# Eight pairs of up rows moved from the seam to the stage of the dense product, in a two-layer block on one core

## The chip, the core and the metric

The kernel runs on one NeuronCore of a Trainium2 chip. Its engines are TensorE (PE in the profile, with PEld for its weight loads), VectorE (DVE), ScalarE (ACT), GpSimd (POOL) and SyncE (SP, which here only issues transfers); 16 DMA engines move data between HBM and the core's SBUF. The metric is the device time of one execution in microseconds (us), less is better. All arithmetic is float32.

## The reference, cut to what matters

Two transformer-like layers run over 256 tokens of width 2048. The change lies in the last part of the first layer, a retrieval of single-neuron experts. For every token and each of 8 heads, 16 of 16384 experts are chosen, 128 in all; the token's output is the weighted sum of the 128 rows of the table `peer_up` that belong to them:

```python
top_s, pos = lax.top_k(cand, PEER_TOPK)
idx = jnp.take_along_axis(cand_idx, pos, axis=-1)
gate = jax.nn.softmax(top_s, axis=-1)
...
u_sel = jnp.take(expert_down, ib, axis=0)
act = jnp.einsum('tkd,td->tk', u_sel.astype(jnp.float32), hb.astype(jnp.float32))
w = gb * jax.nn.gelu(act, approximate=False)
v_sel = jnp.take(expert_up, ib, axis=0)
return jnp.einsum('tk,tkd->td', w, v_sel.astype(jnp.float32))
```

The result is added to the residual stream x, which the second layer multiplies by its large matrices.

## The kernel before, in words

**How the tokens lie.** The 256 tokens are two tiles of 128, one token to a partition; X holds x. "Row (h, n)" below means: for one tile and head (h counts both, 0 to 15), the n-th chosen expert of each of the 128 tokens. There are 256 such rows for the down table and 256 for the up table.

**Two ways for the up table.** Its 2048 columns are cut at 1152 (`LEFT`). The *left* part is gathered: POOL issues one indirect transfer for each of the 256 rows, 128 pieces of 1152 numbers (`load_up`, lines 2267 to 2284, issued at 2282). A row that has landed is used in one of two ways. Either PE multiplies it by a diagonal matrix of the weights, which ScalarE makes (`spread_weight`, line 2309), and sums rows in PSUM (`sum_up`, line 2325, three products with two weight passes each); DVE later adds the three banks to X (`add_sums`, line 2335). Or DVE multiplies it by the weights and adds it to X itself (`add_up`, line 2291). The *right* part (896 columns) isn't gathered: the weights of each token are spread into two dense matrices of 16384 experts by 128 tokens, and PE multiplies these with the whole right part, which SP loads in 128 pieces of 128 experts (`load_dense`, line 2412; `dense_rows`, line 2426, products at 2423; each step i uses one piece for both tiles).

**How the matrices are made.** Four tokens form a group, 64 groups in all. For each, DVE marks the expert's coordinates in 128 columns (`mark_group`, one comparison at line 2378 and four at 2383), PE multiplies the marks (`spread_group`, line 2393), ScalarE copies the product out of PSUM (`take_group`, line 2401). The first 29 groups run beside the last down rows.

**The seam.** The last 35 groups (29 to 63) run after the down rows, in a loop that PE, ACT and DVE each have (lines 3515, 3326, 3435); between the groups stand *pairs* of up rows: of each pair PE sums one and DVE adds the other. `up_rows_in_order` (line 209) lists all 256 rows: 64 early ones, which PE sums; then 32 pairs of which the first `MIDDLE_PAIRS` have a row that PE sums; then 128 rows that DVE adds. Two pairs go ahead of the loop (`READY_PAIRS`), three beside groups 29 to 31, and the rest beside groups 32 to 63, as `middle_pair` (line 259) says: in the kernel before, one beside each odd group. After the loop DVE adds the sums of the third PSUM group (`add_sums(2)`), and PE starts the dense product once all groups are copied and these sums are read.

**Beside the dense product** DVE adds the rows that are left (line 3440), 150 of them before the change; after the hundredth and the hundred and tenth some small work for the next layer's tables stands in between. All rows from the 65th on share five places in SBUF ("third" in `up_place`, line 230), used in turn: POOL may load row m when row m - 5 has been summed or added. The pieces of the right part have five places as well (`dense_place`).

**The way out.** Behind step 120 of the dense product, and behind the next three, PE turns a quarter of X for the second layer (`x_turned_pe`, line 2461, products at 794). The first turn waits for all added rows but the last one, the second for the last:

```python
t, q = TURN_ORDER[j]
if j < 4:
    pe.wait_ge(ups_added, len(ADDED) - NT + t + 1)
```

The last four steps run bank by bank, and the second layer's first product (line 771) follows. SP issues two of its weight pieces behind dense load 112 and the others behind dense load 127 and the row before the last.

Of the kernel before, what the change touches and what calls it, by code (L numbers as in the profile page):

```python
# [195 lines left out]
TILE_GROUPS = P // GROUP  # L196
# [5 lines left out]
SUM_GROUPS = (0, 1, 2)  # L202


MIDDLE_PAIRS = 21
READY_PAIRS = 2


def up_rows_in_order():
# [3 lines left out]
    for i, (up, other) in enumerate(zip(summed, added)):  # L213
        ups += [up + (2 if i < MIDDLE_PAIRS else None,), other + (None,)]
    for first, second in ((8, 10), (9, 11), (12, 14), (13, 15)):
# [7 lines left out]
EARLY_UPS = 2 * 2 * TOPK  # L223
MIDDLE = EARLY_UPS + 2 * MIDDLE_PAIRS
LATE_DENSE = 123
# [33 lines left out]
def middle_pair(g):  # L259

    if g < TILE_GROUPS:
        return READY_PAIRS + g - FIRST_FREE_GROUP if g >= FIRST_FREE_GROUP else None
    return READY_PAIRS + TILE_GROUPS - FIRST_FREE_GROUP + (g - TILE_GROUPS) // 2 if g % 2 else None


def group_of(h, n):

    g = (h - LAST_OF_TILE[0]) * TOPK + n - GROUP_SLOT
    return g if 0 <= g and h < ROW_HEADS - 1 else None
# [7 lines left out]
FIRST_FREE_GROUP = group_of(ROW_HEADS - 2, TOPK - 1) + 1  # L277
# [152 lines left out]
def program(nc, I, out, table, stream, wide, narrow, latent, early, matrices, up_left, up_right):  # L430
    ctx = ExitStack()
    with ctx:
# [2836 lines left out]
        def _(act):  # L3269
# [56 lines left out]
            for g in range(FIRST_FREE_GROUP, GROUPS):  # L3326
                if g == TILE_GROUPS:
                    take_weights(act, 1)
                if middle_pair(g) is not None:
                    spread_weight(act, EARLY_UPS + 2 * middle_pair(g))  # L3330
                take_group(act, g)
# [45 lines left out]
        def _(dve):  # L3377
# [57 lines left out]
            for g in range(FIRST_FREE_GROUP, GROUPS):  # L3435
                mark_group(dve, g)
                if middle_pair(g) is not None:
                    add_up(dve, EARLY_UPS + 2 * middle_pair(g) + 1)
# [157 lines left out]
```

## Time and profile before

| what | value |
|---|---|
| median of 3 runs | 3555.2 us (3554.14 to 3556.41) |
| the profiled execution: time | 3551.64 us |
| its span in the trace | 3549.8 us |
| PE busy | 3034.7 us (85%) |
| DVE busy | 2046.7 us (58%) |
| ACT busy | 1315.5 us (37%) |
| POOL busy | 2330.2 us (66%) |
| read from HBM | 868.38 MB, 245 GB/s over the span |
| mean granted clock of PE | 0.937 of full speed |

Every duration of the trace is from the one profiled execution; its span starts at the first instruction. The stages of this case lie between 1613 us (the last down row) and 2105 us (the first product of the second layer). Busy time of an engine includes no waiting; the time at which a matmul ends is modelled, so two neighbours can overlap in the list.

### The profile page before, as it was taken

The page shows a single profiled execution, that of the slowest core. Times are in us where ns is not written, and L with a number is a line of the kernel's source. Part 1 is how long each engine was busy: PE and PEld are TensorE (multiplying, and loading weights), DVE is VectorE, ACT ScalarE, POOL GpSimd, SP SyncE. Part 2 cuts the span into 40 slices and gives each one's busy share as a digit, 9 for nine tenths or more (in the row PEclk, how much of TensorE's full clock was granted, in tenths as well). Part 3 has the DMA queues.
Part 4 walks back from the last instruction along what each step waited for, and adds up shares of the span by engine and source line. Part 5 has one row for each costly group of instructions (what it writes and reads, how often), then busy time and mean ns, then how long its engine had stood idle before and what let it go on. Part 6 is the DMA issues. An engine that isn't in the chain of part 4 may idle for free.

```text
span 3549.8 us, 39445 instructions
## 1 busy us (share of the span) xinstructions
PE 3034.7 (85%) x13828; PEld 2302.1 (65%) x13828; DVE 2046.7 (58%) x3039; ACT 1315.5 (37%) x1926; POOL 2330.2 (66%) x1216
## 2 busy tenths in 40 slices
PE   9999999995534411268999999999999999999998
PEld 7888878884212200145555558888888888888887
DVE  8998165229999999988765632222322223435444
ACT  6777576442100000023100014444444444545553
POOL 2021667876687787765545518788788778878665
PEclk9999999997777755699999999999999999999999
DMA  7455544668999999997999965555555555555445
GB/s 232 135 150 145 172 143 159 212 204 351 361 411 418 420 420 393 420 366 266 339 408 407 408 233 176 173 173 173 166 178 172 170 167 175 174 184 180 148 144 171
DMA packets 251358, 878.28 MB, mean 247 GB/s; under 512 B 30241, under 2 KB 33441, under 8 KB 217377
## 3 DMA queue, kind: packets, MB, share of 16 engines
q1 hardware_dynamic: 171424, 450.75, 39.6%
q0 software_dynamic: 76288, 421.30, 29.9%
q10 hardware_dynamic: 3456, 3.77, 0.3%
q8 instruction: 111, 1.82, 0.2%
q14 instruction: 79, 0.64, 0.1%
HBM read 868.38 MB, written 2.10 MB: 245 GB/s over the span
## 4 chain that ended last, share of the span: by engine, by line
PE 71%; DVE 12%; POOL 8%; DMA 3%; issue 3%; DVEq 2%; ACT 1%; ACTq 0%; SPq 0%; POOLq 0%
PE products L771 42%; PE products L2423 10%; POOL arena L2231 7%; PE products L1642 7%; DVE arena L2241 4%; PE products L2325 2%; DMA arena<-peer_down_in,arena 2%; PE products L2393 1%; PE products L1312 1%; DVE arena L2383 1%; PE products L2983 1%; PE products L1418 1%; PE products L2945 1%; PE products L1335 1%; DVE weights_low L730 1%
## 5 line engine op out<-in xcount | busy, mean ns | idle before, releaser
L730 POOL TENSOR_TENSOR weights_low<-arena,weights_high 128x1024 fp32r<-128x1024 f32 x484 | 1188.3, 2463 | 402.7 <-ACT weights_high L718 388.7
L718 ACT ACTIVATE weights_high<-arena 128x1024 fp32r<-128x1024 f32 x588 | 621.3, 1059 | 967.6 <-PE products L771 845.8
L771 PE MATMUL products<-weights_high,input_high 128*128 128x512 f32 x2352 | 952.1, 405 | 14.8 <-DVE weights_low L730 13.1
L771 PE MATMUL products<-weights_low,input_high 128*128 128x512 f32 x2352 | 920.8, 391 | 0.0
L771 PE MATMUL products<-weights_high,input_low 128*128 128x512 f32 x2352 | 918.6, 391 | 0.0
L2241 DVE SCALAR_TENSOR_TENSOR arena<-arena 128x2048 f32<-128x2048 f32 x256 | 577.1, 2288 | 28.9 <-DMA arena<-peer_down_in,arena 27.7
L2231 POOL DMA_INDIRECT arena<-peer_down_in,arena x256 | 483.8, 1890 | 153.4 <-DVE arena L2241 77.8
L771 PEld LDWEIGHTS products<-weights_high,input_high 128*128 128x128 f32 x2352 | 443.1, 188 | 104.7 <-DVE weights_low L730 15.4
L771 PEld LDWEIGHTS products<-weights_low,input_high 128*128 128x128 f32 x2352 | 442.3, 188 | 96.1
L771 PEld LDWEIGHTS products<-weights_high,input_low 128*128 128x128 f32 x2352 | 443.5, 189 | 85.9 <-issue 0.2
L2282 POOL DMA_INDIRECT arena<-up_left_in,arena x224 | 279.6, 1248 | 262.7 <-DVE arena L2291 158.1
L2291 DVE SCALAR_TENSOR_TENSOR arena<-arena 128x1152 f32<-128x1152 f32 x171 | 242.2, 1418 | 140.1 <-DMA arena<-up_left_in,arena 139.4
L1577 POOL TENSOR_TENSOR weights_low<-arena,weights_high 128x1024 fp32r<-128x1024 f32 (+2 forms) x115 | 258.1, 2254 | 91.5 <-ACT weights_high L1513 88.8
L2325 PE MATMUL products<-over_halves 128*128 128x512 f32 (+1 forms) x192 | 74.9, 542 | 188.3 <-DMA over_halves<-up_left_in,arena 176.1
L2423 PE MATMUL products<-arena,over_halves 128*128 128x512 f32 (+1 forms) x512 | 213.4, 540 | 2.7 <-issue 1.6
L2423 PE MATMUL products<-arena 128*128 128x512 f32 (+1 forms) x512 | 213.0, 539 | 0.0
L2325 PEld LDWEIGHTS products<-over_halves 128*128 128x128 f32 x192 | 37.2, 210 | 232.2 <-issue 218.7
L1352 DVE TENSOR_TENSOR arena<-products,arena 128x128 f32<-128x128 f32 x96 | 29.9, 353 | 239.8 <-PE products L1312 239.8
L1513 ACT ACTIVATE weights_high<-arena 128x1024 fp32r<-128x1024 f32 (+2 forms) x112 | 109.0, 974 | 136.7 <-PE products L1642 127.2
L2423 PEld LDWEIGHTS products<-arena,over_halves 128*128 128x128 f32 x512 | 96.7, 190 | 96.4 <-issue 59.9
L2423 PEld LDWEIGHTS products<-arena 128*128 128x128 f32 x512 | 97.3, 190 | 95.1 <-issue 61.2
L2454 ACT ACTIVATE arena<-arena 128x16 f32<-128x16 f32 x16 | 3.5, 216 | 413.6 <-DVE arena L2246 413.6
(394 smaller groups left out, 4139.5 us busy)
## 6 DMA issues: line engine op xcount, KB each, us to landing
arena<-dsa_in SPq DMA_DIRECT2D x320, 512.0 KB, 3.5
arena<-w_in_in SPq DMA_DIRECT2D x128, 512.0 KB, 3.7
arena<-up_right_in SPq DMA_DIRECT2D x128, 448.0 KB, 6.8
arena<-mla_wide_in SPq DMA_DIRECT2D x88, 512.0 KB, 3.5
arena<-w_attn_o_in SPq DMA_DIRECT2D x32, 512.0 KB, 3.8
arena<-w_out_in SPq DMA_DIRECT2D x32, 512.0 KB, 4.7
arena<-peer_w_query_in SPq DMA_DIRECT2D x32, 512.0 KB, 5.9
arena<-dsa_w_out_in SPq DMA_DIRECT2D x32, 512.0 KB, 3.8
```

What stands on the lines that cost most here:

```text
L718: nc.scalar.activation(w_hi[:, u % RING, :, at], ring[:, u % RING, :, at], ACT.Copy).then_inc(hi_made, 1)
L730: ops.tensor_tensor(w_lo[:, u % RING, :, at], ring[:, u % RING, :, at], w_hi[:, u % RING, :, at].bitcast(F32), op=ALU.subtract).then_inc(l ...
L771: mm = nc.tensor.matmul(PS[:, bank(b) + t, 0:width], x[:, x0 + n, at], y, start=n == 0 and m == 0, stop=n == len(parts) * PK - 1 and m == 2)
L1513: nc.scalar.activation(mla_half(0, n)[:, at], ringf[:, n % RING, at], ACT.Copy).then_inc(hi_made, 1)
L1577: nc.gpsimd.tensor_tensor(w_lof[:, n % RING, at], ringf[:, n % RING, at], w_hif[:, n % RING, at].bitcast(F32), op=ALU.subtract).then_inc(l ...
L1642: mm = nc.tensor.matmul(banks[:, t, 0:width], x[:, x0 + PK * u + k, q], y, start=u == 0 and k == 0 and m == 0, stop=last and k == PK - 1 a ...
L2231: pool.indirect_dma_start(down_place(j), None, I["peer_down"][0], bass.IndirectOffsetOnAxis(ap=experts[:, r, t, p, n:n + 1], axis=0))\
L2241: nc.vector.scalar_tensor_tensor(out=row, in0=row, scalar=1.0, in1=h2[:, t], op0=ALU.mult, op1=ALU.mult, accum_out=acts[:, h % 2, n:n + 1])\
L2282: pool.indirect_dma_start(up_places[at], None, up_left, bass.IndirectOffsetOnAxis(ap=experts[:, r, t, p, n:n + 1], axis=0))\
L2291: nc.vector.scalar_tensor_tensor(out=X[:, t, 0:LEFT], in0=up, scalar=weights[:, t, h // 4, h % 2, n:n + 1], in1=X[:, t, 0:LEFT], op0=ALU.m ...
L2325: mm = nc.tensor.matmul(PS[:, b, 0:at.stop - at.start], diag_of(m), up[:, at], start=m == first, stop=m == last)
L2423: return nc.tensor.matmul(PS[:, DENSE_BANKS[t, q], 0:at.stop - at.start], spread[t][:, i], dense[place][:, at], start=i == 0, stop=last)
```

## The change

Thirteen pairs instead of 21 have a row that PE sums. Beside groups 32 to 63 stands one pair for every fourth group (33, 37, ... 61) in place of one for every second. The order of the rows and of their loads is the same. The 16 rows of the last eight pairs come after the loop: DVE adds all of them beside the dense product (166 rows there in place of 150; 179 added rows in all in place of 171). The rest of the code follows from the two lines.

```diff
@@ -202,7 +202,7 @@
-MIDDLE_PAIRS = 21
+MIDDLE_PAIRS = 13
 READY_PAIRS = 2
@@ -260,7 +260,7 @@
     if g < TILE_GROUPS:
         return READY_PAIRS + g - FIRST_FREE_GROUP if g >= FIRST_FREE_GROUP else None
-    return READY_PAIRS + TILE_GROUPS - FIRST_FREE_GROUP + (g - TILE_GROUPS) // 2 if g % 2 else None
+    return READY_PAIRS + TILE_GROUPS - FIRST_FREE_GROUP + (g - TILE_GROUPS) // 4 if g % 4 == 1 else None
```

## Rows read from the trace of the kernel before

**Rows 1.** The page's chain that ended last: shares by engine and by line.

```profile
PE 71%; DVE 12%; POOL 8%; DMA 3%; issue 3%; DVEq 2%; ACT 1%; ACTq 0%; SPq 0%; POOLq 0%
PE products L771 42%; PE products L2423 10%; POOL arena L2231 7%; PE products L1642 7%; DVE arena L2241 4%; PE products L2325 2%; DMA arena<-peer_down_in,arena 2%; PE products L2393 1%; PE products L1312 1%; DVE arena L2383 1%; PE products L2983 1%; PE products L1418 1%; PE products L2945 1%; PE products L1335 1%; DVE weights_low L730 1%
```

**Rows 2.** Windows of 25 us; the first line names the columns.

```profile
core 0: us, PE busy (x) PEld busy (x) DVE busy (x) ACT busy (x) POOL busy (x), PEclk, DMA share, GB/s
1400.00:1425.00 25.00, 0.00 (x0) 0.00 (x0) 25.00 (x23) 0.00 (x0) 21.39 (x12) 0.50 1.01 421
...
1675.00:1700.00 25.00, 22.45 (x115) 15.19 (x114) 24.45 (x58) 12.42 (x16) 17.05 (x11) 1.00 0.83 251
...
1850.00:1875.00 25.00, 25.00 (x68) 12.63 (x67) 15.41 (x12) 0.00 (x0) 10.50 (x11) 1.00 1.03 409
```

**Rows 3.** A window behind the dense stage, same columns.

```profile
2105.00:2300.00 195.00, 195.00 (x911) 161.76 (x910) 54.00 (x71) 83.49 (x97) 144.70 (x60) 1.00 0.54 168
```

**Rows 4.** DVE's instructions in the seam, in order of time: start, duration, what.

```profile
1649.70 1.42 DVE L2291 SCALAR_TENSOR_TENSOR arena<-arena 128x1152 f32<-128x1152 f32 x1 [0.82 <-DMA arena<-up_left_in,arena]
...
1669.13 1.41 DVE L2291 SCALAR_TENSOR_TENSOR arena<-arena 128x1152 f32<-128x1152 f32 x1
1670.63 0.69 DVE L2378 TENSOR_TENSOR arena<-arena 128x512 f32<-128x512 f32 x1
...
1672.27 0.68 DVE L2378 TENSOR_TENSOR arena<-arena 128x512 f32<-128x512 f32 x1
...
1712.02 1.41 DVE L2291 SCALAR_TENSOR_TENSOR arena<-arena 128x1152 f32<-128x1152 f32 x1
1715.29 1.49 DVE L2335 TENSOR_TENSOR arena<-products,arena 128x512 f32<-128x512 f32 x3 [1.86 <-PE products L2325]
```

**Rows 5.** PE's instructions at the end of the seam.

```profile
1712.16 1.16 PE L2393 MATMUL products<-arena 128*128 128x128 f32 x8 [0.47 <-DVE arena L2383]
1713.15 2.10 PE L2325 MATMUL products<-arena 128*128 128x512 f32 x6
```

**Rows 6.** The chain of waits, the dense product; PE's weight loads at the first turn.

```profile
1716.88 327.98 PE products L2423 x872
...
2080.82 0.14 PEld L794 LDWEIGHTS products<-arena 128*128 128x128 f32 x1 [0.24 <-issue]
```

**Rows 7.** DVE's instructions beside the dense product.

```profile
2026.14 1.42 DVE L2291 SCALAR_TENSOR_TENSOR arena<-arena 128x1152 f32<-128x1152 f32 x1 [0.84 <-DMA arena<-up_left_in,arena]
2028.42 1.42 DVE L2291 SCALAR_TENSOR_TENSOR arena<-arena 128x1152 f32<-128x1152 f32 x1 [0.87 <-DMA arena<-up_left_in,arena]
...
2065.00 1.42 DVE L2291 SCALAR_TENSOR_TENSOR arena<-arena 128x1152 f32<-128x1152 f32 x1 [1.11 <-DMA arena<-up_left_in,arena]
2067.56 1.42 DVE L2291 SCALAR_TENSOR_TENSOR arena<-arena 128x1152 f32<-128x1152 f32 x1 [1.14 <-DMA arena<-up_left_in,arena]
```

**Rows 8.** ACT's last copy of the seam.

```profile
1713.35 1.04 ACT L2401 ACTIVATE arena<-products 128x512 f32<-128x512 f32 x1 [0.40 <-PE products L2393]
```

**Rows 9.** DVE by line from 1717 to 2070: count | busy, mean ns | idle before.

```profile
L2291 DVE SCALAR_TENSOR_TENSOR arena<-arena 128x1152 f32<-128x1152 f32 x150 | 212.5, 1418 | 135.2 <-DMA arena<-up_left_in,arena 134.7
```

**Rows 10.** The page's DMA issues: count, KB each, us to landing.

```profile
arena<-up_right_in SPq DMA_DIRECT2D x128, 448.0 KB, 6.8
```

**Rows 11.** POOL's issues of up rows.

```profile
1644.43 1.83 POOL L2282 DMA_INDIRECT arena<-up_left_in,arena  x1 [6.41 <-PE products L2325]
...
1715.53 0.95 POOL L2282 DMA_INDIRECT arena<-up_left_in,arena  x1 [1.27 <-PE products L2325]
1716.78 0.94 POOL L2282 DMA_INDIRECT arena<-up_left_in,arena  x1 [0.30 <-issue]
```

**Rows 12.** PE behind an idle stretch, and a window's granted clock (PEclk).

```profile
929.39 6.08 PE L2325 MATMUL products<-over_halves 128*128 128x512 f32 x12 [25.26 <-DMA over_halves<-up_left_in,arena]
...
942.17 4.04 PE L2325 MATMUL products<-over_halves 128*128 128x512 f32 x12
...
930.00:932.00 2.00, 2.00 (x3) 0.67 (x2) 1.80 (x3) 0.00 (x0) 1.70 (x2) 0.50 1.08 401
```

## The prediction, made before the changed kernel was run

> **What bounds the kernel now.** I read the page's chain of waits first: TensorE (PE) carries 71% of it, and line 2423, the dense product of the up table's right part, 10% of the span [rows 1]. Then the windows, for the two stages that the diff touches. In the seam (some 1636 to 1717 us) DMA moves only about 250 GB/s at a share of 0.83, and VectorE (DVE) is busy 24.4 of 25 us. In the dense stage (1717 to 2105) two things are full at once: PE is busy 25.0 of 25 us, and the DMA engines stand at a share of 1.03 and 409 GB/s until the last up row has landed [rows 2]. After 2105 PE is busy nearly without a gap [rows 3], so whatever the dense stage's end moves, the kernel's end moves.
>
> In the seam DVE sets the pace. From 1669.13 to 1712.02 nine rounds of two groups and one row-add take 42.9 us, 4.77 each, with no idle printed; a group without an add takes 1.64 (1670.63 to 1672.27), so an add costs 4.77 - 2 x 1.64, near 1.50 [rows 4]. PE needs 1.16 us a group and 2.10 a pair, overlapping [rows 5].
>
> The dense product starts at 1716.88, takes 3.01 us for each of its 128 steps (328.0 us for 872 products, eight to a step), and reaches the first turn, behind step 120 (counted from 0), at 2080.82 [rows 6]. That turn waits for the 170th of 171 added rows, the next for the last. Now they come early: the last add starts at 2067.56 and ends at 2069.0, 11.8 us ahead [rows 7]. This slack is what the change spends.
>
> **The change, part by part.** *Removed from the seam:* eight pairs, that is eight row-adds of DVE, eight triples of PE products with their scaled identities on ScalarE. Only DVE's count, PE and ScalarE having idle time. Of the eight adds seven lay ahead of the last group's marks: 7 x 1.50 = 10.5 us. A wait of 0.82 us for an up row before the add at 1649.70 goes too, since that row is now wanted later. The end gains as well: from the last marks' end (1712.02) DVE added a row, waited 1.86 us for PE to sum the last pair, added three banks (1.49), and the dense product started 4.86 us after the marks [rows 4]. With the last pair at group 61, the three bank adds can follow the marks at once, beside the last group's products (1.16) and ScalarE's copy (1.04); both are over 2.4 us after the marks [rows 5, 8]. I take 2.5, a gain of 2.4. Together 10.5 + 0.8 + 2.4 = **13.7 us** (12.9 if the 0.82 stays, 14.2 if the bank adds cost nothing beyond the copy and small gaps in the seam close). The dense product starts near 1703.2 and reaches the first turn near 2067.1.
>
> *Moved behind the seam:* sixteen rows, sixteen adds of 1.42 us on DVE. In the dense stage DVE adds 150 rows in 212 us of 353 and waits for the rows' transfers the rest of the time [rows 9], so the adds as such cost nothing; if that cover went, they would cost 16 x 1.51 = 24 us. The transfers are the cost. POOL issues the same loads in the same order into the same five places; but a row is 128 x 1152 x 4 bytes, 0.590 MB, and sixteen of them now come where DMA is full: 9.44 MB at 409 GB/s, 23.1 us. POOL's wait for PE's sums becomes one for DVE's adds; behind it only further up loads queue. SP's queue is as before: dense loads, and behind the last of them the weights of the next stage.
>
> *The wait that takes its place.* Bytes give its end. From the dense start to the last add DMA needed 2067.56 - 1716.88 = 350.7 us. Add 23.1. Add the dense loads that land meanwhile: at 2067.56 PE had done 116 steps, in the new kernel it stands behind step 120 with loads up to 123 in their places; I count five, 5 x 0.459 MB at 409 GB/s, 5.6 us (3.4 to 6.7 for three to six) [rows 2, 10]. Take off what comes earlier: two loads were issued at 1715.53 and 1716.78, right at the dense start [rows 11]; now the last pair is free two groups earlier and they fall in the idle seam, worth at most 2 x 1.44 = 2.9 us; I take half, 1.5. So 350.7 + 23.1 + 5.6 - 1.5 = 377.9 us after 1703.2: the last row is there at 2081.1, the one before it is added by then, and PE, at its turn since 2067.1, goes on. **Stall 14.0 us** (10.4 with the small counts: 350.7 + 23.1 + 3.4 - 2.9 gives 2077.5; 16.6 with the large ones, no loads come early and a dense start at 1704.0).
>
> *The clock.* PE idles for that long just ahead of its last seven steps and the next stage. After an idle stretch of 25 us the granted clock was 0.50 and twelve products took 6.08 us at 929.39 against 4.04 at 942.17, when it was full [rows 12]. I charge that difference, **2.0 us**; the bound below is 0, were the clock to hold, that above 3.0, half of the 6.08 us, were all of them slow.
>
> Behind the turn nothing else is new: DVE has two weight splits after its last add, done before PE's third turn needs them; the dense loads from 124 on wait for PE's steps as before.
>
> **Sum:** -13.7 + 14.0 + 2.0 = **+2.3 us**. Against the profiled execution, 3551.6 us (span 3549.8 and 1.8 around it), that is 3553.9. This execution lies 3.6 us below the median of the runs, 3555.2, so I put the difference on the median: **3557.5 us**.
>
> **The rivals.** *Hidden rows (faster).* If DMA had room in the dense stage, the sixteen rows would land beside the others and the seam's gain would stay. Between 1400 and 1425 the same engines moved 421 GB/s [rows 2]; at 421 the 377.9 us become 367.1, the stall 3.2, the clock's part 2.0 at most: -13.7 + 3.2 + 2.0 = -8.5, 3546.7 us. With no stall at all -13.7, 3541.5 us. It decides once the stall is under 4.6 us. Against it: a share of 1.03 in the stage, at 409 GB/s [rows 2]; and the rows here are pieces of 4.6 and 3.6 KB (1152 and 896 numbers) where the 421 were moved in pieces of 8 KB (2048). Chance 0.13. The Trainium skill (DMA: Bandwidth & Descriptors, section Where 436 GB/s comes from) puts the ceiling at 435 GB/s, set by the 16 ports into SBUF. By that figure, as an estimate, 26 GB/s would be unused in this stage, in 364 us about the 9.4 MB that are moved, and the time would come out near 3541. The trace does not agree: the stage moves 409, at a share that leaves nothing idle.
>
> *Rows go on landing slowly (slower).* In the shared stage a row comes every 2.28 us (2026.14 to 2028.42), at the end, after two weight loads, every 2.56 [rows 7]. My sum lets rows come faster once PE has stopped and no dense load is under way. If five places can't feed more than that, the 150th add, at 2067.56 - 13.7 = 2053.9, is followed by fifteen at 2.28 or 2.56: 34.2 or 38.4 us, and 1.42 for the add. The stall is then 22.4 or 26.6, the sum +10.7 or +14.9: 3565.9 or 3570.1 us. It decides above 2.04 us a row over these fifteen (a stall of 18.8). Against: with little else under way, the load issued at 1644.43 let its row be added at 1649.70 [rows 4, 11]; 5.3 us and 1.4 for the add make 6.7 for a place, with the hops between some 1.4 us a row for five places. For: five of the fifteen still share DMA with the dense rows. Chance 0.22.
>
> *The seam doesn't shorten.* If PE and not DVE held it, only the 2.4 us at the end would be won: the dense start near 1714.5, the last row at 2092.4, the turn at 2078.4, stall 14.0: -2.4 + 14.0 + 2.0 = +13.6, 3568.8 us. DVE shows no idle there, so 0.03.
>
> **How the numbers follow.** A measurement of this kernel tells about 0.2%, 7.1 us, from no change. My forecast (the two shifts cancel) gets 0.62, all of it within 0.2%: its own range is 3551 (stall 10.4, clock 0, gain 14.2: -3.8) to 3562 (stall 16.6, clock 3.0, gain 12.9: +6.7). Hidden rows are the 0.13 of faster; the slow landing and the seam that stays make 0.25 of slower. The range takes in the forecast's bounds and the cheaper form of the slow landing: 3550 to 3567; outside are the hidden rows and the dearer forms, some 0.2 together.
>
> **What would show it.** Right: the dense product's first step 13 to 14 us earlier; 166 adds behind it, and the last near 2081, later than now; an idle stretch of PE ahead of the first turn, some 14 us, ended by line 2291; half clock for a few us behind it; the dense end within a few us of 2105. Wrong in the stall: PE reaching its turn with the rows already added (DMA had room), or rows 2.3 us apart while PE waits. Wrong in the gain: the seam's rounds of four groups and one add not taking 4 x 1.64 + 1.50 = 8.1 us.

## The result, and the profile after

Over 20 runs of each kernel the changed one takes 3559.6 us (median) and the one before 3554.1 us: a ratio of 1.0016, 95% interval 1.001 to 1.0023, some 5.5 us more. The bound set ahead for telling a change was 0.2%, 7.1 us; with 20 runs a side the difference is clear of zero all the same, and the interval's upper end lies just beyond 0.2%. The change is slightly slower.

The two profiled executions differ by more, 3563.4 against 3551.6 us. Part of that is scatter of single executions (the runs of one kernel spread over some 10 us): the mark of group 32, ahead of which the two programs are alike, stands at 1639.48 in place of 1636.00, and 3.2 us more lie behind the second layer's first product, where the programs are alike again (1448.2 us to the end against 1445.0; the other kernels of this document take 1445.6 to 1448.6 there). So I compare from that mark to that product. The mark and the first product of line 771, the kernel before first:

```profile
1636.00 0.69 DVE L2378 TENSOR_TENSOR arena<-arena 128x512 f32<-128x512 f32 x1 [4.08 <-ACT arena L2366]
2104.81 0.80 PE L771 MATMUL products<-weights_high,input_high 128*128 128x512 f32 x1
```
```profile
1639.48 0.75 DVE L2378 TENSOR_TENSOR arena<-arena 128x512 f32<-128x512 f32 x1 [2.34 <-ACT arena L2366]
2113.42 0.79 PE L771 MATMUL products<-weights_high,input_high 128*128 128x512 f32 x1
```

From the mark to that product the kernel before took 2104.81 - 1636.00 = 468.8 us, the changed one 2113.42 - 1639.48 = 473.9: **5.1 us more**, in line with the runs. By stretches:

| stretch | before | after | difference |
|---|---|---|---|
| mark of group 32 to the dense product | 80.9 | 67.3 | -13.6 |
| dense product to the end of step 120 | 364.4 | 366.0 | +1.6 |
| wait ahead of the first turn | 0 | 14.5 | +14.5 |
| first turn and step 121 | 3.45 | 6.12 | +2.7 |
| rest, to the second layer's first product | 20.1 | 20.1 | 0 |

The second and the third difference aren't two causes: the wait lasts until the rows are in, so what PE loses ahead of it shortens it. The run that keeps PE busy, below, shows by how much.

The windows of the changed kernel (columns as in [rows 2]). In the seam DVE is as full as before, with DMA at little more than half its former share; in the dense stage PE and DMA are both full; and behind it PE is idle, at a lower clock, as it wasn't before:

```profile
1675.00:1700.00 25.00, 20.21 (x118) 14.89 (x117) 24.72 (x67) 14.01 (x16) 7.36 (x6) 1.00 0.48 149
...
1850.00:1875.00 25.00, 25.00 (x69) 12.64 (x68) 15.61 (x11) 0.00 (x0) 9.95 (x11) 1.00 1.03 409
...
2050.00:2075.00 25.00, 22.76 (x61) 11.05 (x59) 14.80 (x11) 0.00 (x0) 10.47 (x10) 1.00 1.03 409
2075.00:2100.00 25.00, 12.78 (x36) 7.18 (x37) 14.99 (x13) 1.79 (x3) 5.59 (x4) 0.66 0.54 185
```

DVE's instructions at the end of the seam, against [rows 4]: one add for four groups, 8.02 us from add to add (1691.52 to 1699.54), and the three bank adds right behind the last marks, with no wait for PE:

```profile
1691.52 1.42 DVE L2291 SCALAR_TENSOR_TENSOR arena<-arena 128x1152 f32<-128x1152 f32 x1
...
1699.54 1.41 DVE L2291 SCALAR_TENSOR_TENSOR arena<-arena 128x1152 f32<-128x1152 f32 x1
...
1703.28 1.11 DVE L2383 TENSOR_SCALAR arena<-arena 128x128 f32<-128x128 f32 x4
1704.31 1.49 DVE L2335 TENSOR_TENSOR arena<-products,arena 128x512 f32<-128x512 f32 x3
```

PE's instructions, against [rows 6]: the dense product's start, and the place of the first turn (line 794). The bracket says for how long PE was idle and for whom:

```profile
1706.75 3.28 PE L2423 MATMUL products<-arena,over_halves 128*128 128x384 f32 x4 [1.14 <-ACT arena L2401]
...
2071.09 1.67 PE L2423 MATMUL products<-arena 128*128 128x384 f32 x4
2087.22 1.12 PE L794 MATMUL products<-arena 128*128 128x128 f32 x4 [14.46 <-DVE arena L2291]
2088.13 3.19 PE L2423 MATMUL products<-arena,over_halves 128*128 128x384 f32 x4
2091.11 2.39 PE L2423 MATMUL products<-arena 128*128 128x384 f32 x4
2093.34 0.60 PE L794 MATMUL products<-arena 128*128 128x128 f32 x4
```

The wait ends with DVE's second-last add, and DVE itself waits for the rows' transfers ([rows 7] are the same before the change). The fully shared part still gives a row every 2.56 us; once PE has stopped, ten adds start between 2071.24 and 2087.2, nine steps of 1.8 us:

```profile
2066.26 1.42 DVE L2291 SCALAR_TENSOR_TENSOR arena<-arena 128x1152 f32<-128x1152 f32 x1 [1.13 <-DMA arena<-up_left_in,arena]
2068.83 1.42 DVE L2291 SCALAR_TENSOR_TENSOR arena<-arena 128x1152 f32<-128x1152 f32 x1 [1.15 <-DMA arena<-up_left_in,arena]
2071.24 2.85 DVE L2291 SCALAR_TENSOR_TENSOR arena<-arena 128x1152 f32<-128x1152 f32 x2 [1.00 <-DMA arena<-up_left_in,arena]
...
2085.74 2.88 DVE L2291 SCALAR_TENSOR_TENSOR arena<-arena 128x1152 f32<-128x1152 f32 x2 [0.47 <-DMA arena<-up_left_in,arena]
```

The clock, in windows of 2 us (columns as in [rows 2]): full when PE stops, 0.50 while it waits and for the first 5 us of products behind the wait:

```profile
2072.00:2074.00 2.00, 0.76 (x2) 0.00 (x0) 1.99 (x2) 0.00 (x0) 1.07 (x1) 1.00 1.02 411
2074.00:2076.00 2.00, 0.00 (x0) 0.00 (x0) 1.51 (x2) 0.00 (x0) 1.70 (x2) 0.88 1.04 395
2076.00:2078.00 2.00, 0.00 (x0) 0.00 (x0) 1.35 (x1) 0.00 (x0) 1.70 (x2) 0.50 0.94 359
...
2090.00:2092.00 2.00, 2.00 (x4) 0.92 (x3) 1.68 (x2) 0.00 (x0) 0.00 (x0) 0.50 0.00 0
2092.00:2094.00 2.00, 2.00 (x8) 1.15 (x8) 0.00 (x0) 0.02 (x1) 0.00 (x0) 0.86 0.00 0
```

### The profile page after: what moved, and what is told of

Read it like the earlier page. It is cut to its first block, busy times and chain, and to the rows that moved or that the text cites. A ratio compares the mean times of both kernels' runs of the same rounds, so it can differ in the third digit from the quotient of the medians.

```text
span 3561.6 us, 39333 instructions
## 1 busy us (share of the span) xinstructions
PE 3027.0 (85%) x13780; PEld 2301.1 (65%) x13780; DVE 2049.9 (58%) x3047; ACT 1314.2 (37%) x1918; POOL 2303.1 (65%) x1216
## 4 chain that ended last, share of the span: by engine, by line
PE 67%; DVE 11%; POOL 9%; DMA 7%; issue 3%; DVEq 2%; ACT 1%; ACTq 0%; SPq 0%; POOLq 0%
PE products L771 41%; POOL arena L2231 7%; PE products L2423 7%; PE products L1642 6%; DVE arena L2241 4%; DMA arena<-up_left_in,arena 3%; DMA arena<-peer_down_in,arena 3%; PE products L2325 2%; DVE arena L2383 1%; PE products L1312 1%; PE products L2393 1%; PE products L2983 1%; DVE arena L2291 1%; PE products L1418 1%; PE products L2945 1%
## 5 line engine op out<-in xcount | busy, mean ns | idle before, releaser
L2282 POOL DMA_INDIRECT arena<-up_left_in,arena x224 | 249.6, 1114 | 309.7 <-DVE arena L2291 200.1
L2291 DVE SCALAR_TENSOR_TENSOR arena<-arena 128x1152 f32<-128x1152 f32 x179 | 253.5, 1418 | 146.8 <-DMA arena<-up_left_in,arena 145.8
```

The source lines that it names most:

```text
L2282: pool.indirect_dma_start(up_places[at], None, up_left, bass.IndirectOffsetOnAxis(ap=experts[:, r, t, p, n:n + 1], axis=0))\
L2291: nc.vector.scalar_tensor_tensor(out=X[:, t, 0:LEFT], in0=up, scalar=weights[:, t, h // 4, h % 2, n:n + 1], in1=X[:, t, 0:LEFT], op0=ALU.m ...
```

## The experiments

Eight kernels in two groups, each group on one chip beside the kernel before (median 3553.7 us in the first, 3554.2 in the second). "From the mark" below is the time from group 32's mark to the second layer's first product, 468.8 us before and 473.9 in the changed kernel. The first four start from the changed kernel.

### Is it the moved rows? Without the last sixteen

```diff
-    return ups
+    return ups[:-16]
```

> The changed kernel without its last sixteen up rows: they are neither loaded nor added, so the output lacks their part of the experts' sum. My theory (the sixteen transfers fill a DMA that was full, and PE waits for them): the seam's gain of 13.6 us stays, the dense product still starts at half clock for some 3 us (1.6 lost), PE reaches its first turn with the rows added, no wait of 14.5 us and no 2.7 us of slow clock behind it. Against the kernel before: -12 us, ratio 0.9966, within 2 us. Rival (the seam doesn't pay, or the loss sits elsewhere than at the turn): no faster than -3 us.

Measured: 3540.7 us, ratio 0.9961 (0.9947 to 0.9975), -13.1 us by the medians. The dense product starts 66.9 us after the mark (67.3 in the changed kernel), and PE makes its first turn without a pause, at full speed:

```profile
2069.13 1.67 PE L2423 MATMUL products<-arena 128*128 128x384 f32 x4
2070.63 0.60 PE L794 MATMUL products<-arena 128*128 128x128 f32 x4
```

From the mark 454.4 us, 14.4 less than before. The seam does pay, and the moved rows take back all of it and more. The slow start of the dense product was not there in this execution (its first four products took 1.77 us, not 3.28); more on that below.

### Transfers or adds? Sixteen rows added but not loaded

```diff
+SKIPPED = tuple(range(95, 255, 10))
...
-def uses_of(place, n):
+def uses_of(place, n, skip=()):
...
-        uses[at] = uses.get(at, 0) + 1
+        uses[at] = uses.get(at, 0) + (i not in skip)
...
-UP_TABLE = uses_of(up_place, len(UPS))
+UP_TABLE = uses_of(up_place, len(UPS), SKIPPED)
...
             for m in range(EARLY_UPS, len(UPS)):
-                load_up(pool, m)
+                if m not in SKIPPED:
+                    load_up(pool, m)
```

> The changed kernel with all its adds, but sixteen of the rows beside the dense product aren't loaded: each is added from what lies in its place from the row five before, so the output has these sixteen rows wrong. The adds stay, the transfers go. My theory (transfers, not adds): as without the rows altogether, -12 us against the kernel before, within 3 us, PE's wait at the first turn under 2 us. Rival (DVE's sixteen adds or their place in its queue are the cost): as the changed kernel, +5 us, the wait of some 14 us stays. In between (-5 to 0) would be a share of both.

Measured: 3541.9 us, ratio 0.9968 (0.9956 to 0.998), -11.8 us; from the mark 454.6, as without the rows. The list of line 2294 (2291 in the other kernels; this one has three lines more ahead) shows that DVE still makes all 179 adds and ends them at 2066.0, and PE's turn (line 797 here) doesn't wait:

```profile
L2294 DVE SCALAR_TENSOR_TENSOR arena<-arena x179: 1406/1418/1421, 1620.7 to 2064.6; 128x1152 f32<-128x1152 f32 x179
```
```profile
2068.88 1.67 PE L2426 MATMUL products<-arena 128*128 128x384 f32 x4
2070.38 0.60 PE L797 MATMUL products<-arena 128*128 128x128 f32 x4
```

So the sixteen adds cost nothing and the sixteen loads cost everything: the rival of DVE's adds falls. The edit takes POOL's sixteen issues away together with their transfers, so it doesn't part these two. While the dense product shares DMA the issues don't set the pace: POOL itself waits there for the add that frees a place, 1.62 us ahead of the issue at 2070.51. Behind PE's stop they may, as the last section says.

### What does the clock cost? PE kept busy through the wait

```diff
+            if j == 0:
+                for k in range(10, 0, -1):
+                    pe.wait_ge(ups_added, len(ADDED) - NT + 1 - k)
+                    stay_awake(pe, 0, 9)
             if j < 4:
                 pe.wait_ge(ups_added, len(ADDED) - NT + t + 1)
```

> The changed kernel, but PE does nine idle transposes into a free bank for each of the last ten rows that it waits for. The wait itself stays. My theory (the clock falls while PE waits, and the first turn and the step behind it take 6.1 us in place of 3.45): about 2.7 us faster than the changed kernel, +2.5 against the kernel before (ratio 1.0007, 1.000 to 1.0015), the first turn's transposes near 0.6 us in place of 1.12, the granted clock at 1.00 behind the wait. Rival (the slow products behind the wait have another cause): no change against the changed kernel, +5.

Measured: 3556.2 us, ratio 1.0007 (0.9998 to 1.0016), +2.5 us: as expected, though the interval reaches from no change to the changed kernel's own ratio. The trace decides more sharply. PE's idle transposes (line 814) fill the wait, and the first turn and its step behind it are back at 3.50 us (2083.00 to 2086.50), in place of 6.12:

```profile
2065.61 1.67 PE L2423 MATMUL products<-arena 128*128 128x384 f32 x4
...
2080.08 1.20 PE L814 MATMUL products<-arena 128*128 128x128 f32 x9 [1.24 <-DVE arena L2291]
2081.49 1.20 PE L814 MATMUL products<-arena 128*128 128x128 f32 x9 [0.21 <-DVE arena L2291]
2083.00 0.66 PE L794 MATMUL products<-arena 128*128 128x128 f32 x4 [0.31 <-DVE arena L2291]
2083.49 1.67 PE L2423 MATMUL products<-arena,over_halves 128*128 128x384 f32 x4
2085.00 1.67 PE L2423 MATMUL products<-arena 128*128 128x384 f32 x4
2086.50 0.60 PE L794 MATMUL products<-arena 128*128 128x128 f32 x4
```

The granted clock stays at 1.00 in every window of 2 us from 2069 to 2089. The clock's share behind the wait is 2.6 us.

The same trace shows what the slow start of the dense product is worth. Here its first four products took 1.77 us, and PE was done with step 120 at 2067.28, which is 431.0 us after the mark (1636.26 here) in place of 433.3 in the changed kernel. The rows were in at 446.7 in place of 447.7. So PE came 2.3 us earlier and went on only 1.0 us earlier; the rest became a longer wait.

### Is it when the rows are asked for? The turns moved back

```diff
                 mm.then_inc(dense_used, 1)
-                j = i - (P - DENSE_LAST - 4)
-                if j >= 0:
-                    x_turned_pe(pe, j)
-            for t, q in STAGED:
+            for j, (t, q) in enumerate(STAGED):
                 for i in range(P - DENSE_LAST, P):
                     mm = dense_product(pe, i, t, q, i == P - 1)
                 mm.then_inc(dense_made, 1)
+                x_turned_pe(pe, j)
```

> The changed kernel with the four turns of X moved back: one behind each of the last four banks' blocks in place of one behind each of steps 120 to 123. PE then has some 12 us of products to do (three steps and one block) before it needs the last rows. The rows come some 4 us later, since four more dense pieces land beside them. My theory (the wait is for rows, and is a matter of when they are asked for): the wait shrinks from 14.5 to 4 to 7 us, the clock's loss to 2 at most: -4 to -8 us against the kernel before (ratio 0.9977 to 0.9989). Rival (the wait is tied to DMA as a whole, so PE is held as long at the dense pieces): +3 to +6 us, as the changed kernel.

Measured: 3550.2 us, ratio 0.9989 (0.998 to 0.9998), -3.6 us; from the mark 463.1, 5.7 less than before. The medians lie just outside the -4 to -8 that I expected, the ratio at its edge. PE now runs through steps 121 to 123, and the wait for rows is gone; in its place PE waits 4.3 us for the last pieces of the right part, and the clock falls once more:

```profile
2084.93 0.91 PE L2423 MATMUL products<-arena,over_halves 128*128 128x384 f32 x2 [2.60 <-DMA arena<-up_right_in]
2087.33 1.65 PE L2423 MATMUL products<-arena,over_halves 128*128 128x384 f32 x2 [1.49 <-DMA arena<-up_right_in]
2089.18 1.65 PE L2423 MATMUL products<-arena,over_halves 128*128 128x384 f32 x2 [0.20 <-DMA arena<-up_right_in]
2090.62 1.06 PE L794 MATMUL products<-arena 128*128 128x128 f32 x4
```

So the wait has the size that I expected, but it is the rival's wait, for dense pieces. DMA is still full there (a share of 1.03 at 412 GB/s between 2080 and 2085): ask later for the rows, and the next load over the same engines is late, by less. Not all of it is the rows': the kernel before waits 0.9 us for these pieces too (at 2095.01), and the one with 17 pairs and late turns, below, 2.3.

### Do the late turns help by themselves? The kernel before with them

The same edit, made to the kernel before (21 pairs).

> The kernel before (21 pairs) with the turns of X behind the last four blocks, as in the run with 13 pairs. There is no wait at the turns to shorten, so by my theory nothing is won: 0 to +3 us against the kernel before, the plus because the next layer's first quarters come later. Rival (the late turns are better in themselves, and the gain with 13 pairs had nothing to do with the rows): -5 to -9 us.

Measured: 3556.0 us, ratio 1.0005 (0.9996 to 1.0014): nothing won. From the mark 468.6 us, and behind the second layer's first product a new wait of 1.73 us, for DVE's adds of the dense sums (line 2446 here). The gain with 13 pairs was the rows'.

### In between: 17 pairs

```diff
-MIDDLE_PAIRS = 13
+MIDDLE_PAIRS = 17
-    return READY_PAIRS + TILE_GROUPS - FIRST_FREE_GROUP + (g - TILE_GROUPS) // 4 if g % 4 == 1 else None
+    return READY_PAIRS + TILE_GROUPS - FIRST_FREE_GROUP + 3 * (g // 8 - TILE_GROUPS // 8) + (1, 4, 6).index(g % 8) if g % 8 in (1, 4, 6) else None
```

> 17 pairs, between the two kernels: twelve beside groups 32 to 63, three to eight groups, the last at group 62. My theory: each pair taken out of the seam saves 1.5 us and brings the rows 3.3 us later against PE's first turn (11.8 us early at 21 pairs, 14.5 late at 13). At 17 the slack is 11.8 - 4 x 3.3 = -1.4: four adds, 6.0 us, and some 1 us at the seam's end are won, a wait of 0 to 2 us is paid, the clock holds. Against the kernel before -4 to -7 us, ratio 0.998 to 0.9989, faster than both kernels. Rival (the wait doesn't shrink in proportion, say because a fixed delay stands behind DMA): halfway between the two kernels, +2 to +4 us.

Measured: 3547.1 us, ratio 0.9979 (0.997 to 0.9988), -7.2 us: faster than both kernels. From the mark 462.3, 6.5 less than before: the dense product starts 72.6 us after the mark (8.2 earlier than before), and the wait at the turn is down to 1.63 us, with the products behind it at full speed:

```profile
2076.49 0.66 PE L794 MATMUL products<-arena 128*128 128x128 f32 x4 [1.63 <-DVE arena L2291]
2079.99 0.60 PE L794 MATMUL products<-arena 128*128 128x128 f32 x4
```

The rows' lateness grows with the number of pairs moved, though not in a straight line. My 11.8 us for 21 pairs was the last add against the start of the turn; the waits at 17 and 13 pairs end with the second-last add. With that add on every side, and the end of step 120, the rows are 15.0 us early at 21 (2066.4 against 2081.4), 1.6 late at 17 and 14.5 late at 13: 4.2 us a pair up to the crossing and 3.2 behind it, where PE stands still and rows come faster (1.8 us each in place of 2.56). That 3.3 us a pair from 11.8 gave the wait at 17 pairs so closely is in part luck.

### Both together: 17 and 15 pairs with the late turns

The two edits above together; for 15 pairs, ten beside the groups for which the remainder of g by 16 is 1, 4, 7, 10 or 13.

> 17 pairs and the late turns. My theory: rows and dense pieces are there when PE asks, no wait of over 1 us, the seam's 7 us are kept less what the late turns cost by themselves: -4 to -7 us against the kernel before, as 17 pairs with the early turns within 2 us. Rival (the late turns help whatever the number of pairs): 4 us or more better than 17 pairs alone.

> 15 pairs (ten beside groups 32 to 63, five to sixteen groups) and the late turns. My theory: the seam gives six adds and some 2 us at its end, 11 us; with the first turn asked for some 12 us later the rows are in time, or late by 0 to 2 us; the late turns cost 1 to 2. Against the kernel before -7 to -10 us (ratio 0.9972 to 0.998), the best of all. Rival (the wait for the last dense pieces that came up with 13 pairs stays, 4 us and a slow clock): -3 to -5.

Measured: with 17 pairs 3550.8 us, ratio 0.9987 (0.9978 to 0.9996), -3.4; with 15 pairs 3547.0 us, ratio 0.9975 (0.9965 to 0.9985), -7.2 by the medians and -8.9 by the ratio. With 17 pairs I missed: both together are 3.8 us slower by the medians than 17 pairs alone, where I expected at most 2, though the two intervals overlap. PE waits 2.3 us for the last pieces, with DMA at a share of only 0.28 between 2080 and 2085, so it is not a full DMA that holds them back here, and what does stays open; it waits 1.73 us more behind the second layer's first product, the late turns' own price. The rival (late turns help whatever the number) falls all the more. For 15 pairs the waits for the last pieces are 1.5 us together, without loss of clock, and the late turns' own 1.75 us comes behind:

```profile
2080.08 0.91 PE L2423 MATMUL products<-arena,over_halves 128*128 128x384 f32 x2 [1.06 <-DMA arena<-up_right_in]
2081.18 0.91 PE L2423 MATMUL products<-arena,over_halves 128*128 128x384 f32 x2 [0.20 <-DMA arena<-up_right_in]
2082.32 0.91 PE L2423 MATMUL products<-arena,over_halves 128*128 128x384 f32 x2 [0.23 <-DMA arena<-up_right_in]
...
2098.94 0.66 PE L794 MATMUL products<-arena 128*128 128x128 f32 x4 [1.75 <-DVE arena L2446]
```

Against 17 pairs with early turns the two intervals overlap: which of them is the best isn't settled.

## Why the prediction was right

By its steps, against the two profiled executions:

- **The seam's gain**, 13.7 us forecast, 13.6 measured. The round of four groups and one add was forecast at 8.1 us and takes 8.02; from the last marks to the dense product it takes 2.4 us in place of 4.86, as taken from [rows 5, 8].
- **The adds**, forecast at nothing: shown by the run that kept them and left out the transfers.
- **The wait**, 14.0 us forecast from bytes, 14.5 measured. That the sixteen loads cause it is shown by the same run. That it came within half a microsecond is in part luck, for two misses offset each other. By bytes the last row was due 377.9 us behind the dense start; its add began some 380.4 behind it (2087.2 - 1706.8), 2.5 later. PE, for its part, reached its turn some 2 us later than forecast, mostly by the slow start below. The bytes were right: 10.9 MB more than before moved between the dense start and the last add (the two windows below, the kernel before first, columns as in [rows 2]: 404 GB/s over 350.7 us, 401 over 380.5), against 11.1 by the forecast's 27.2 us at 409 GB/s. The rate wasn't: in the last 16.1 us (2071.1 to 2087.2), most of them PE's wait, DMA moved 319 GB/s.

```profile
1716.88:2067.56 350.68, 350.46 (x932) 177.07 (x933) 214.95 (x168) 4.47 (x6) 169.59 (x146) 1.00 1.02 404
```
```profile
1706.75:2087.20 380.45, 366.00 (x968) 184.88 (x968) 236.81 (x183) 4.47 (x6) 167.40 (x161) 0.98 1.01 401
```

- **The clock behind the wait**, 2.0 forecast, 2.7 measured in the stretch, 2.6 by the run that kept PE busy. The row that I priced it with was from a stretch with fewer products; the size was right within a microsecond.
- **Not foreseen**: 1.6 us at the dense product's start, whose first four products ran at half clock in this execution (3.28 us in place of 1.74, with a granted clock of 0.50 from 1708 to 1710). The five kernels with 13 pairs are the same program up to there; two of their profiled executions show it (this one and the one with late turns), three don't (1.77). So it comes in some executions only, and I had no term for it. It didn't add 1.6 us to the time: the rows were still to come, and most of it was taken from the wait.

The sum was +2.3 us, the same stretches measured +5.1, the runs +5.5. The forecast of "no change by 0.2%" held, and so did its cause (what the seam gives, the wait takes); its centre was some 3 us low. Of that, 2.2 us are the rows: PE went on at its turn 2.5 us later than before, counted from the mark (447.7 in place of 445.2), where I had 0.3 (-13.7 + 14.0). The other 0.7 us are the clock behind the wait.

Of the rivals, hidden rows fell on DMA's share: 1.03 at 409 GB/s, as before. The sentence of the Trainium skill (DMA: Bandwidth & Descriptors, section Where 436 GB/s comes from) on a ceiling of 435 GB/s gave no room here; no window of 25 us between 1715 and 2065 passed 411. Slow landing fell on the size of the wait, 14.5 us where it needed 18.8. By its pace it didn't fall: the fifteen rows behind the 150th add of the stage (2053.49 to 2085.74) came every 2.15 us, more than its 2.04. What saved the forecast was that this 150th add came earlier than the rival had it, 414.0 us after the mark in place of 417.9, and that the rows behind PE's stop took 1.8 us each, slower than my 1.4 to 1.5 but faster than its 2.28. That the seam wouldn't shorten fell at once.

## What to carry to other kernels

Work moved off an engine that sets the pace in one stage has to be priced in the stage where it lands by every resource it uses there, not by the engine that executes it: here the adds were free and their transfers weren't. With one resource full, count bytes from a known end to the new one, and compare it with the time at which the next consumer asks; that gave the bytes within 2% and the last row within 2.5 us, and led to the crossing point (near 17 pairs, where 1.6 us of wait is left and 7 us are gained). Ask also whether the resource stays full to the end: here it didn't, once only the rows were left. Where a wait of PE is forecast, add the slow clock behind it from a row of the same trace.

## What the runs showed that I had not expected

Once PE had stopped, the rows did not come at the pace of DVE's adds (1.42 us), although PE, standing still, freed no place for another dense piece, and DMA's share fell to 0.89 between 2071 and 2087. POOL's issues of the up rows, 0.94 us each while they come singly, took 1.0 to 2.0 us when several places were free at once:

```profile
2070.51 0.94 POOL L2282 DMA_INDIRECT arena<-up_left_in,arena  x1 [1.62 <-DVE arena L2291]
2072.93 1.98 POOL L2282 DMA_INDIRECT arena<-up_left_in,arena  x1 [1.48 <-DVE arena L2291]
2075.22 1.41 POOL L2282 DMA_INDIRECT arena<-up_left_in,arena  x1 [0.30 <-issue]
2076.93 1.96 POOL L2282 DMA_INDIRECT arena<-up_left_in,arena  x1 [0.30 <-issue]
2079.19 1.21 POOL L2282 DMA_INDIRECT arena<-up_left_in,arena  x1 [0.30 <-issue]
2080.71 1.02 POOL L2282 DMA_INDIRECT arena<-up_left_in,arena  x1 [0.31 <-issue]
```

From 2072.93 to 2081.7 POOL waited for no place. With 0.30 us between them this is 1.5 to 2.3 us an issue, so POOL may be what set the 1.8 us a row there; that wasn't tried. The last row was issued by then, and 5 us more passed until its add.
